# Queries and gates of three attention groups: one product for both token halves of the operand, and a sum on VectorE

## The edit

For groups 1 to 3, the queries and the gate come in blocks of 256 columns instead of 512: one chunk (all eight row tiles of the weights) per block, two blocks for each. The upper and lower parts of the operand lie side by side in one tile, and one product of an upper weight tile streams both, 512 columns, into a whole PSUM bank; the product of the lower weight tile adds its 256 columns to the first half of that bank. VectorE then adds the two halves of each bank into SBUF (`terms_summed`), in one instruction per block. ScalarE's copy of the upper part of the queries, VectorE's subtraction for the lower part, and the Silu of the gate read that sum in SBUF, each in one instruction for four heads, where two instructions read PSUM before.

```diff
-    for g in range(NG):
-        std(f"nsa_q{g}", nw, g * HALF, KD, "tr", "C")
-        std(f"nsa_g{g}", nw, NSA_W + g * HALF, KD, "tr", "C")
+    for part, col in (("q", 0), ("g", NSA_W)):
+        std(f"nsa_{part}0", nw, col, KD, "tr", "C")
+        for g in range(1, NG):
+            for b in range(2):
+                name, at = f"nsa_{part}{g}_{b}", col + (2 * g + b) * T
+                plan.block(name, [((name, 0), nw[:, at:at + T].rearrange("(k p) n -> p k n", p=P), range(KD), T, 0, T,
+                                   True)], "wide", "C")
...
-        return [(f"nsa_{part}{g + 1}", c) for part in "qg" for c in range(2)]
+        return [(f"nsa_{part}{g + 1}_{b}", 0) for part in "qg" for b in range(2)]
...
-        xhi = {s: sb(f"xhi{s}", [P, KD, T], F32R) for s in "ABC"}
-        xlo = {s: sb(f"xlo{s}", [P, KD, T], F32R) for s in "ABC"}
+        xhi = {s: sb(f"xhi{s}", [P, KD, T], F32R) for s in "AB"}
+        xlo = {s: sb(f"xlo{s}", [P, KD, T], F32R) for s in "AB"}
+        xC = sb("xC", [P, 2, KD, T], F32R)
+        xhi["C"], xlo["C"] = xC[:, 0], xC[:, 1]
...
                 def queries(g):
+                    if g:
+                        split_until(plan.ahead(plan.upto[f"nsa_q{g}_1"]))
+                        act.wait_ge(queries_summed, 2 * g)
+                        q_on(nc.scalar.activation(q_hi, qsum, ACT.Copy))
+                        return
...
                 def gate(g):
+                    if g:
+                        split_until(plan.ahead(plan.upto[f"nsa_g{g}_1"]))
+                        act.wait_ge(gates_summed, 2 * g)
+                        gg_on(nc.scalar.activation(sgg[g % 2], sgg[g % 2], ACT.Silu))
+                        return
                     name = f"nsa_g{g}"
                     before_block(name)
-                    if g >= 2:
-
-                        act.wait_ge(operand_ready, xt_no[("PV", g - 2, 1)] + 1)
...
+                qs_on, gs_on = signal(queries_summed), signal(gates_summed)
+
+                def terms_summed(part, g, b):
+
+                    name = f"nsa_{part}{g}_{b}"
+                    block_wait(dve, name)
+                    whole = acc_all[plan.block_no[name] % 2][:]
+                    to, on = (qsum, qs_on) if part == "q" else (sgg[g % 2], gs_on)
+                    freed[name] = on(nc.vector.tensor_reduce(
+                        to[:, 2 * b:2 * b + 2], whole.rearrange("p f (a t) -> p f t a", a=2), AX_X, ALU.add))
+
                 def queries_lo(g):
 
+                    dve.wait_ge(queries_hi_ready, g + 1)
+                    if g:
+                        q_lo_on(nc.vector.tensor_tensor(q_lo, qsum, q_hi.bitcast(F32), ALU.subtract))
+                        return
                     name = f"nsa_q{g}"
-                    dve.wait_ge(queries_hi_ready, g + 1)
...
                     scores(g, 0)
                     split_until(fill[2] + 1)
+                    if g + 1 < NG:
+                        terms_summed("q", g + 1, 0)
                     scores(g, 1, range(0, 2))
                     weigh(g, 0)
                     scores(g, 1, range(2, 4))
                     split_until(fill[3] + 1)
                     if g + 1 < NG:
+                        terms_summed("q", g + 1, 1)
                         queries_lo(g + 1)
                     weigh(g, 1)
                     split_until(fill[3] + 2)
+                    if g + 1 < NG:
+                        terms_summed("g", g + 1, 0)
                     gated_g(g, 0)
                     split_until(fill[3] + 3)
+                    if g + 1 < NG:
+                        terms_summed("g", g + 1, 1)
                     gated_g(g, 1)
...
-                    if part is not None and j // 2 != part:
+                    if part is not None and 2 * j // len(ks) != part:
                         continue
...
+                    elif blk["orient"] == "wide":
+                        for f in range(2):
+                            wh, wl = hi[:, j, f * P:f * P + P], lo[:, j, f * P:f * P + P]
+                            nc.tensor.matmul(ps[f][:], wh, xC[:, :, k, :], start=start, stop=False, skip_group_check=True)
+                            ins = nc.tensor.matmul(ps[f][:, 0:T], wl, xhi["C"][:, k], start=False, stop=stop,
+                                                   skip_group_check=True)
```

More of the change, by code:

```diff
@@ L464, in xt_needed @@
             return ("norm", n, two)
+    if name[:5] in ("nsa_q", "nsa_g") and name[5] != "0":
+        return ("norm", "nsa", 3)
     if name == "nsa_b":
@@ L601, in build @@
         sgg = [k3(f"sgg{i}", 1024, 4) for i in range(2)]
+        qsum = k3("qsum", 1024, 4)
         nmax = [small[:, 16 + 12 * i:28 + 12 * i] for i in range(2)]
@@ L722, in build @@
         queries_ready = sem("queries_ready")
+        queries_summed = sem("queries_summed")
+        gates_summed = sem("gates_summed")
         group_gate_ready = sem("group_gate_ready")
@@ L728, in build @@
         group_gated_ready = sem("group_gated_ready")
-        acc = [[ctx.enter_context(nc.psum_tensor(f"acc{p}{m}", [P, HALF], F32)) for m in range(2)] for p in range(2)]
+        acc_all = [ctx.enter_context(nc.psum_tensor(f"acc{p}", [P, 2, HALF], F32)) for p in range(2)]
+        acc = [[a[:, m] for m in range(2)] for a in acc_all]
         misc_all = ctx.enter_context(nc.psum_tensor("misc", [P, MISC, HALF], F32))
```

## What the kernel has to compute

```python
def nsa_layer(h, g_norm, w_in, w_out, ...):
    proj = rmsnorm(h, g_norm) @ w_in                     # 256 x 1024 @ 1024 x 4144
    q, gate, bgate = jnp.split(proj, [q_w, q_w + NSA_W], axis=-1)
    ...                                                  # 4 groups of 4 heads of 128: scores, softmax, values
    y = (jax.nn.silu(gate.astype(jnp.float32)) * o).astype(h.dtype) @ w_out
    return h + y
```

## Where the time went without the edit

| | before |
|---|---|
| time, median of 3 runs | 874.59 us (874.34 to 874.89) |
| profiled execution, its time and its span | 874.28 us, 872.2 us |
| TensorE busy, VectorE busy, ScalarE busy | 99%, 67%, 56% of the span |
| TensorE in the chain of waits that ended last | 94% |
| group 1, from 390.70 to 427.34 us: span, VectorE busy, ScalarE busy | 36.64, 23.85, 26.68 us |
| granted TensorE clock in group 1, share of DMA | 1.00, 0.37 |

### Its profile

One profiled execution on the slowest core, in us unless ns is written; L12 is line 12 of the kernel. 1 busy time (PEld: TensorE's weight loads), 2 busy tenths in 40 slices (PEclk: granted clock), 3 DMA queues, 4 the chain that ended last, 5 costly groups with the idle time before them and its releaser, 6 DMA issues.

```text
span 872.2 us, 12252 instructions
## 1 busy us (share of the span) xinstructions
PE 860.3 (99%) x4866; PEld 744.6 (85%) x4866; DVE 582.4 (67%) x916; ACT 489.4 (56%) x742; POOL 38.1 (4%) x48
## 2 busy tenths in 40 slices
PE   8999999999999999999999999999999999999996
PEld 7998888888899999989898788888888887888884
DVE  5976676655757775758486466788458548777565
ACT  6434544436655675858778456654534437766430
POOL 0000000001010000000000001200020000000001
PEclk9999999999999999999999999999999999999999
DMA  9865644553573877443343457574754527544511
GB/s 317 283 200 185 191 141 151 206 185 105 195 264 128 281 239 231 146 145 98 108 134 98 145 193 223 169 244 168 264 197 165 171 95 244 190 139 151 188 54 48
DMA packets 80663, 154.34 MB, mean 177 GB/s; under 512 B 3744, under 2 KB 12064, under 8 KB 80608
## 3 DMA queue, kind: packets, MB, share of 16 engines
q1 hardware_dynamic: 79104, 149.17, 50.9%
q0 software_dynamic: 1360, 4.33, 1.6%
q10 hardware_dynamic: 144, 0.07, 0.0%
HBM read 152.51 MB, written 1.05 MB: 176 GB/s over the span
## 4 chain that ended last, share of the span: by engine, by line
PE 94%; ACT 2%; DVE 2%; issue 1%; DMA 1%; POOL 0%; POOLq 0%; SPq 0%; DVEq 0%; ACTq 0%
PE acc L2109 11%; PE acc L2110 10%; PE acc L2111 10%; PE acc L2091 10%; PE acc L2093 10%; PE acc L2092 10%; PE acc L2118 7%; PE acc L2120 7%; PE acc L2119 7%; PE misc L2138 3%; PE misc L2270 2%; PE misc L2259 1%; PE acc L2132 1%; PE acc L2131 1%; DVE wlo L1400 1%
## 5 line engine op out<-in xcount | busy, mean ns | idle before, releaser
L1400 DVE TENSOR_TENSOR wlo<-raw,whi 128x2048 fp32r<-128x2048 f32 (+2 forms) x143 | 317.8, 2233 | 104.0 <-ACT whi L930 103.4
L930 ACT ACTIVATE whi<-raw 128x2048 fp32r<-128x2048 f32 (+2 forms) x143 | 266.9, 1872 | 134.6 <-PE acc L2111 72.4
L2109 PE MATMUL acc<-whi,xhiA 128*128 128x512 f32 x272 | 107.9, 397 | 0.0
L2110 PE MATMUL acc<-wlo,xhiA 128*128 128x512 f32 x272 | 106.0, 390 | 0.0
L2111 PE MATMUL acc<-whi,xloA 128*128 128x512 f32 x272 | 106.0, 390 | 0.0
L2091 PE MATMUL acc<-whi,xhiA 128*128 128x512 f32 x240 | 93.9, 391 | 0.0
L2093 PE MATMUL acc<-whi,xloA 128*128 128x512 f32 x240 | 93.5, 389 | 0.0
L2092 PE MATMUL acc<-wlo,xhiA 128*128 128x512 f32 x240 | 93.4, 389 | 0.0
L2118 PE MATMUL acc<-xhiC,whi 128*128 128x256 f32 x256 | 73.1, 286 | 0.5 <-ACT arena L1098 0.5
L2120 PE MATMUL acc<-xhiC,wlo 128*128 128x256 f32 x256 | 72.4, 283 | 0.0
L2119 PE MATMUL acc<-xloC,whi 128*128 128x256 f32 x256 | 72.4, 283 | 0.0
(11 more groups left out here) (301 smaller groups left out, 1713.7 us busy)
## 6 DMA issues: line engine op xcount, KB each, us to landing
raw<-in_w_in_dram SPq DMA_DIRECT2D x36, 1024.0 KB, 5.2
raw<-in_ret_w_in_dram SPq DMA_DIRECT2D x22, 1024.0 KB, 5.2
raw<-in_nsa_w_in_dram SPq DMA_DIRECT2D x16, 1024.0 KB, 5.3
raw<-in_kv_w_dram SPq DMA_DIRECT2D x12, 1024.0 KB, 5.1
raw<-in_ret_w_out_dram SPq DMA_DIRECT2D x8, 1024.0 KB, 5.0
raw<-in_ple_w_gate_dram SPq DMA_DIRECT2D x8, 1024.0 KB, 5.1
raw<-in_nsa_w_out_dram SPq DMA_DIRECT2D x8, 1024.0 KB, 5.1
raw<-in_cmp_w_k_dram SPq DMA_DIRECT2D x4, 1024.0 KB, 5.5
```

The lines of the kernel that those rows point to most:

```text
L930: nc.scalar.activation(whi[plan.slot[c]][:, 0:size], raw_part(c), ACT.Copy).then_inc(hi_done, 1)
L1400: nc.vector.tensor_tensor(wlo[plan.slot[c]][:, 0:size], raw_part(c), whi[plan.slot[c]][:, 0:size].bitcast(F32), ALU.subtract).then_inc(lo_ ...
L2109: nc.tensor.matmul(o, xh, hi[:, j, off:off + cols], start=start, stop=False)
L2110: nc.tensor.matmul(o, xh, lo[:, j, off:off + cols], start=False, stop=False)
```

## Forecast, written ahead of the run

TensorE was taken to bound the kernel; its saving of about 0.6 us a group against a wait of about 1.4 us left about 0.8 us lost in each of three groups, 2.4 us: 876.9 us, range 873.0 to 880.0 us.

## Measured

Change in run time: +0.23%.

The kernel after the change takes 876.53 us (median of 11 runs, 876.46 to 877.02), the kernel before 874.47 us beside it: 2.06 us slower, a ratio of 1.0023 with a 95% interval of 1.0015 to 1.0031.

A forecast was written before the change was run, and what follows sets the result against it.

The forecast's parts named there:

- TensorE's saving: On TensorE, two products replace three in each of 192 pairs: about 0.009 us each, 1.8 us in all, 0.6 us a group.
- The 0.351 us of the forecast: Forecast time of one product of 512 columns (about 0.231 us) and one of 256 (0.12 us), against 0.360 us before.
- Ahead of the wait: At the fifth transposes' bank, TensorE was forecast to arrive 0.5 us sooner than before the change.
- Each sum: On VectorE, four sums of 1,024 elements a group were forecast at about 1.2 us each.
- The delay of the multiplication: On VectorE, the multiplication at 415.75, with 0.91 us of slack, was to start about 1.7 us later.
- TensorE's wait for the bank: Before the fifth transposes, TensorE would wait about 1.4 us for ScalarE's copy, ending near 421.2 us.
- The net: TensorE's wait less its saving: about 0.8 us lost in each of three groups, 2.4 us in all.
- The rival forecast: Sums cheaper or waits overlapping, no bank late, only TensorE's gain left: 872.8 us; chance given for faster 0.17.

## Looking back

### Why the prediction was right

The main cause: in each of three attention groups VectorE's sums put off a multiplication, and ScalarE's copies of the transposed probabilities wait behind that multiplication and the split of a weight chunk. TensorE waits for the PSUM bank that these copies free, 0.94, 1.14 and 1.11 us by the profile, before it can start its fifth set of transposes, which takes the same bank. The three groups together grew by 1.89 us of the 2.06 us. With one of a group's four sums moved behind the multiplication and all else unchanged the kernel took 873.16 us instead of 876.53 us; with ScalarE's copies put ahead of the chunk split instead, 872.66 us. Both are faster than the 874.6 us before the change. Set against this last kernel, the wait costs 3.87 us and the rest of the change gains 1.94 us.

- **TensorE's saving was forecast at 0.009 us for each of 192 pairs, 1.8 us in all.** A pair is a product of 512 columns and one of 256 in place of three of 256. The mechanism was right, and the sum near. With the one sum moved behind the multiplication, three products in place of each pair cost 1.61 us (874.77 against 873.16 us); the kernel with ScalarE's copies first is 1.94 us below the one before the change. A pair did not cost the same everywhere: 0.347 us in one stretch of group 1, where three products took 0.360 us, and 0.354 us in a stretch of group 0. The 0.351 us of the forecast borrowed 0.231 us for the 512-column product from another stage; in the stretch of group 1 it is 0.347 - 0.12 = 0.227 us. Ahead of the wait 0.5 us a group was forecast, and the kernel with ScalarE's copies first gained 0.45, 0.75 and 0.58 us there. The Trainium skill, on its page "TensorE: Matmul & The Clock Gate", section "Back-to-back issue gap", gives a warm gap of N/2.4 ns plus 2.5 ns for an isolated product, and says itself that this counts too little for a stream of weight loads and products at small N. The trace agrees that it is too little here: by the formula a pair would save one fixed part of 2.5 ns, while 256 columns take 120 ns and the pair of group 1 saves 13 ns.

- **Each sum was forecast at 1.2 us.** Right: the twelve of them took 1.21 to 1.23 us. The Trainium skill, on its page "VectorE: DVE Perf Modes", section "The TRN2 errata — SBUF-src ops pay a fixed extra latency per instruction", has (N + 151)/0.96 ns for an fp32 addition of two tensors from SBUF. For N = 1,024 that gives an estimate of 1.22 us, and the trace agrees with it for this reduction from PSUM too.

- **The delay of the multiplication was forecast at 1.7 us from the second and third sums.** Reckoned from the first score product of group 1 it is 1.4 us (26.61 us after, 25.21 us before). The chain was the right one: second sum, ScalarE's copy of the queries, subtraction, weighting, split, third sum. It was sized 0.3 us too long.

- **TensorE's wait for the bank was forecast at 1.4 us.** The profile notes 0.94, 1.14 and 1.11 us of idle time. Against the kernel with ScalarE's copies first, the fifth transposes start 1.11, 1.40 and 1.31 us later; up to 0.09 us of that arises ahead of the wait. In group 1, in times of the kernel before, the forecast had the bank free at 421.2 us and TensorE there at about 419.85 us, and they came out at 420.83 and 419.43 us: both about 0.4 us too late. That these two errors cancelled was luck; the other two groups come out below the forecast.

- **The net was forecast at 0.8 us a group, 2.4 us in all.** Measured 0.59, 0.59 and 0.71 us, and 2.06 us for the kernel. The rival forecast, that no bank is late and only TensorE's gain stays, at 872.8 us, did not come true, but its number was nearly that of the kernel in which ScalarE's copies go first (872.66 us).

Three things stay open. About 0.2 us of the difference falls outside the three groups, and no run assigns it. Why a pair takes 0.347 us in one stretch and 0.354 us in another is not shown. And the kernel with the sum moved is 0.5 us slower than the one with ScalarE's copies first, of which 0.39 us lies in the three groups (108.24 against 107.85 us). Part of that is a rest of the same wait: in group 1 its fifth transposes start just when the bank comes free, 1.82 us after the sets ahead of them, where the kernel with the copies first takes 1.74 us. Another 0.10 us in that group goes to slower pairs ahead of it.

### What to carry to other kernels

An engine with a third of its time free can still lose time for the engine that sets the end. What counts is where in its ordered list the new work stands: moving one sum of 1.2 us a group from ahead of an instruction that others wait for to one place behind it gave back 3.4 us in three groups. With the sum there and three products in place of each pair, as before the change, the kernel took 874.77 us against 874.6 us before: in that place the sums cost nothing that the runs show. So when work is moved off the busiest engine, follow the list of the engine that takes it to the next instruction that releases a buffer, sum the slack on the way (before the change 0.91 us on VectorE, 0.16 us on ScalarE, and an estimated 0.48 us between the copy that frees the bank and TensorE's use of it, 420.18 - 419.07 - 0.63), and put the new work behind that instruction. The release can also be moved ahead on a third engine: the copies that free a bank go before a bulk conversion that nobody waits for yet.

### What the runs showed that was not expected

- In the stretch of group 1 a product has a fixed part of about 0.013 us, in a stream of fp32r products with a new weight tile each. A product of 256 columns takes there 0.12 us and one of 512 takes 0.227 us at the 2.4 GHz level of the clock (granted 1.00): 256 further columns cost 0.107 us, about one a cycle, and 0.013 us is left that does not depend on them. A pair of 512 and 256 saves just one such part, so the gain comes with the number of products and not with the columns. It is under 4% of the work it touches (0.013 of 0.360 us), and in a stretch of group 0 it was only 0.006 us.
- The two values that each sum adds lie 1 KB apart in PSUM, and the sum still runs at 1.22 us for 1,024 elements: the same as a multiplication of 1,024 elements from SBUF in this kernel, so no penalty shows for the stride.
- Rows of the weight transfers half as long doubled the kernel's packets under 2 KB (12,064 to 24,352), and the transfers of this weight tensor, twelve of them with the shorter rows and four without, landed in 5.4 us instead of 5.3 us (medians). In groups 0 to 2 the profile notes no wait for them.
